# A gated recurrence with the next unit's beginning dealt out one step a level and the last unit's end from the third level on

### Which function is being tuned?

```
def hgrn2_scan(q, v, z, lb, s0, reverse):
    f = lb + (1.0 - lb) * jax.nn.sigmoid(z)
    k = split_heads(1.0 - f, HG_HEADS)
    log_f = split_heads(jnp.log(f), HG_HEADS)
    ...                                  # reversed in time for the second direction
    o, s = gla_chunkwise(q, k, v, log_f, s0)

# S_t = diag(f_t) S_{t-1} + k_t^T v_t ;  o_t = q_t S_t   (per head)
def step(state, inp):
    qi, ki, vi, gi = inp
    bcum = jnp.cumsum(gi, axis=2)
    o_inter = einsum('bhtk,bhkv->bhtv', qi * exp(bcum), state)
    decay = exp(where(incl, bcum[t] - bcum[s], -inf))
    scores = einsum('bhtk,bhsk,bhtsk->bhts', qi, ki, decay)
    o_intra = einsum('bhts,bhsv->bhtv', scores, vi)
    state = state * exp(blast) + einsum('bhsk,bhsv->bhkv', ki * exp(blast - bcum), vi)
```

### Which lines change?

The beginning's first step is split in two (`Keys` on GpSimd, `Floor` on VectorE and ScalarE). Each level takes one step of the next unit's beginning (levels 0 to 4); the end of the last unit takes one step at levels 2 and 3 and two at levels 4, 5 and 6. The filler starts at the first level of each head, with the modulation ahead of the projection, at 1.5 pieces a level in the first layer and 1.1 (1.2 before) in the second. The tables of functions are written one entry to a line; apart from `Floor` they hold what they held.

```diff
@@ class Recurrent: begin
         yield [Keys(self, u)]
+        yield [Floor(self, u)]
         yield [LogSums(self, u)]
@@ run
         first = list(self.begin(0, 0))
-        yield first[0] + first[1] + [MakeMasks(self)] + first[2] + first[3]
+        yield first[0] + first[1] + first[2] + [MakeMasks(self)] + first[3] + first[4]
...
         def between(n):
-            if n + 1 < len(units):
-                yield from self.begin(*units[n + 1])
-            if n:
-                yield from self.end(*units[n - 1])
+
+            begin = self.begin(*units[n + 1]) if n + 1 < len(units) else iter(())
+            end = None
+            for lv in range(LEVELS):
+                piece = list(next(begin, []))
+                if lv >= 2 and n:
+                    end = end or self.end(*units[n - 1])
+                    for _ in range(1 if lv < 4 else 2):
+                        piece += next(end, [])
+                yield piece
 
         def filler_of(hc):
+            yield from beside[hc]()
             if hc + 1 < HGH:
                 yield from self.project(hc + 1)
-            yield from beside[hc]()
...
-            if lv == 2 * (n % 2) and n < len(units):
+            if lv == 0 and n < len(units):
                 others = between(n)
-            for _ in range(2):
-                yield next(others, [])
-            if n % 2 or lv >= 2:
-                owed += 1.5 if self.sides == 2 else 1.2
-                while owed >= 1:
-                    owed -= 1
-                    yield next_piece(filler)
+            yield next(others, [])
+            owed += 1.5 if self.sides == 2 else 1.1
+            while owed >= 1:
+                owed -= 1
+                yield next_piece(filler)
...
-def vector_keys(k, dve, st):
+def vector_floor(k, dve, st):
...
-def scalar_log_sums(k, act, st):
+def scalar_floor(k, act, st):
```

More of the change, by code:

```diff
@@ L2668 @@
 Keys = namedtuple("Keys", "m u")
+Floor = namedtuple("Floor", "m u")
 LogSums = namedtuple("LogSums", "m u")
@@ L3525 @@
 TENSOR = {
[L3526 to L3532, removed]
+    Half: tensor_half,
+    Tokens: tensor_tokens,
+    Root: tensor_root,
+    Vectors: tensor_vectors,
+    RowTurn: tensor_row_turn,
+    TurnIn: tensor_turn_in,
+    TurnOut: tensor_turn_out,
+    StickScores: tensor_stick_scores,
+    StickTurn: tensor_stick_turn,
+    StickValues: tensor_stick_values,
+    DilScores: tensor_dil_scores,
+    DilTurn: tensor_dil_turn,
+    DilValues: tensor_dil_values,
+    Spread: tensor_spread,
+    ModSlab: tensor_mod_slab,
+    ModColumns: tensor_mod_columns,
+    DftRows: tensor_dft_rows,
+    DftCols: tensor_dft_cols,
+    Rope: tensor_rope,
+    DiffScores: tensor_diff_scores,
+    DiffTurn: tensor_diff_turn,
+    DiffValues: tensor_diff_values,
+    SubNorm: tensor_sub_norm,
+    SamePairs: tensor_same_pairs,
+    LevelPairs: tensor_level_pairs,
+    EndTurn: tensor_end_turn,
+    EndSums: tensor_end_sums,
+    EndOut: tensor_end_out,
     HeadRoot: tensor_head_root,
@@ L3535 @@
 VECTOR = {
[L3536 to L3544, removed]
@@ L3545 @@
-    EndStates: vector_end_states, EndOut: vector_end_out, HeadOut: vector_head_out, SplitY: vector_split_y,
-    FfGate: vector_ff_gate, FfUp: vector_ff_up,
+    Copy: vector_copy,
+    Square: vector_square,
+    Scaled: vector_scaled,
+    Rest: vector_rest,
+    NormedX: vector_normed_x,
+    Begin: vector_begin,
+    Vectors: vector_vectors,
+    RowRoots: vector_row_roots,
+    RowScaled: vector_row_scaled,
+    StickScores: vector_stick_scores,
+    StickSums: vector_stick_sums,
+    SplitOut: vector_split_out,
@@ new lines @@
+    DilScores: vector_dil_scores,
+    MixLeast: vector_mix_least,
+    MixGaps: vector_mix_gaps,
+    MixWeigh: vector_mix_weigh,
+    MixSum: vector_mix_sum,
+    Merge: vector_merge,
+    AddTo: vector_add_to,
+    UpA: vector_up_a,
+    UpV: vector_up_v,
+    SetUp: vector_setup,
+    ModRow: vector_mod_row,
+    ModColumns: vector_mod_columns,
+    AdaScaled: vector_ada_scaled,
+    AdaRest: vector_ada_rest,
+    NormedY: vector_normed_y,
+    AddedX: vector_added_x,
+    Rope: vector_rope,
@@ new lines @@
+    DiffScores: vector_diff_scores,
+    DiffMix: vector_diff_mix,
+    SubNorm: vector_sub_norm,
+    Gated: vector_gated,
+    MakeMasks: vector_make_masks,
+    Floor: vector_floor,
+    LogSums: vector_log_sums,
+    LevelDecays: vector_level_decays,
+    SameMasked: vector_same_masked,
+    LogKeys: vector_log_keys,
+    LevelQueries: vector_level_queries,
+    LevelMasked: vector_level_masked,
+    EndDecays: vector_end_decays,
+    EndStates: vector_end_states,
+    EndOut: vector_end_out,
@@ L3547 @@
+    HeadOut: vector_head_out,
+    SplitY: vector_split_y,
+    FfGate: vector_ff_gate,
+    FfUp: vector_ff_up,
 }
 SCALAR = {
-    Prepare: scalar_prepare, Copy: scalar_copy, Square: scalar_square, Root: scalar_root, Scaled: scalar_scaled,
-    Begin: scalar_begin, RowSquare: scalar_row_square, RowRoots: scalar_row_roots, RowScaled: scalar_row_scaled, StickScores: scalar_stick_scores, StickSums: scalar_stick_sums, SplitOut: scalar_split_out,
-    DilScores: scalar_dil_scores, MixNear: scalar_mix_near, MixGaps: scalar_mix_gaps, MixSum: scalar_mix_sum,
@@ L3552 @@
[L3552 to L3555, removed]
+    Prepare: scalar_prepare,
+    Copy: scalar_copy,
@@ new lines @@
+    Square: scalar_square,
+    Root: scalar_root,
+    Scaled: scalar_scaled,
+    Begin: scalar_begin,
+    RowSquare: scalar_row_square,
+    RowRoots: scalar_row_roots,
+    RowScaled: scalar_row_scaled,
+    StickScores: scalar_stick_scores,
+    StickSums: scalar_stick_sums,
+    SplitOut: scalar_split_out,
+    DilScores: scalar_dil_scores,
+    MixNear: scalar_mix_near,
+    MixGaps: scalar_mix_gaps,
+    MixSum: scalar_mix_sum,
+    Gate: scalar_gate,
+    Merge: scalar_merge,
+    UpA: scalar_up_a,
@@ L3556 @@
+    UpV: scalar_up_v,
+    SetUp: scalar_setup,
+    AdaScaled: scalar_ada_scaled,
+    DiffExp: scalar_diff_exp,
+    DiffMix: scalar_diff_mix,
+    SubNorm: scalar_sub_norm,
+    Gated: scalar_gated,
+    Floor: scalar_floor,
+    LogKeys: scalar_log_keys,
+    LevelDecays: scalar_level_decays,
+    EndGaps: scalar_end_gaps,
+    EndDecays: scalar_end_decays,
+    HeadRoot: scalar_head_root,
+    SplitY: scalar_split_y,
+    FfGate: scalar_ff_gate,
     FfUp: scalar_ff_up,
@@ L3558 @@
 GPSIMD = {
-    Prepare: gpsimd_prepare, StickSums: gpsimd_stick_sums,
-    AddedX: gpsimd_added_x, Rope: gpsimd_rope, Keys: gpsimd_keys, LevelDecays: gpsimd_level_decays,
+    Prepare: gpsimd_prepare,
+    StickSums: gpsimd_stick_sums,
+    AddedX: gpsimd_added_x,
+    Rope: gpsimd_rope,
+    Keys: gpsimd_keys,
+    LevelDecays: gpsimd_level_decays,
     EndGaps: gpsimd_end_gaps,
@@ L3563 @@
 SYNC = {
-    Prepare: sync_prepare, LoadX: sync_load_x, BeginRest: sync_begin_rest, SpreadRows: sync_spread_rows, LoadRows: sync_load_rows, LoadDft: sync_load_dft, LoadRope: sync_load_rope,
-    LoadMasks: sync_load_masks, Store: sync_store,
+    Prepare: sync_prepare,
+    LoadX: sync_load_x,
+    BeginRest: sync_begin_rest,
+    SpreadRows: sync_spread_rows,
+    LoadRows: sync_load_rows,
+    LoadDft: sync_load_dft,
+    LoadRope: sync_load_rope,
+    LoadMasks: sync_load_masks,
+    Store: sync_store,
 }
```

### Where does the old version spend its time?

One profiled execution on the slowest core, in us unless ns is written; L12 is line 12 of the kernel. 1 busy time (PEld: TensorE's weight loads), 2 busy tenths in 40 slices (PEclk: granted clock), 3 DMA queues, 4 the chain that ended last, 5 costly groups with the idle time before them and its releaser, 6 DMA issues. The chain is left out here.

```text
span 4201.7 us, 54042 instructions
## 1 busy us (share of the span) xinstructions
PE 3795.5 (90%) x21794; PEld 3180.0 (76%) x21794; DVE 1500.3 (36%) x2882; ACT 1431.8 (34%) x2476; POOL 1373.8 (33%) x1212
## 2 busy tenths in 40 slices
PE   8989999999899999887888788999977888778999
PEld 7767888887679887765777577888875677767887
DVE  3334422243253223434544444111142444443113
ACT  4344422343444223244332233211132533333222
POOL 3313444443144444110333122332322133333443
PEclk9999999999999999887888889999999888889999
DMA  3142223222322322100211411211112011111322
GB/s 120 57 135 83 98 91 100 91 71 71 122 100 91 103 98 81 62 21 1 76 50 56 151 51 37 69 66 61 66 36 67 16 41 31 41 41 56 105 91 71
DMA packets 312762, 301.56 MB, mean 72 GB/s; under 512 B 6794, under 2 KB 309956, under 8 KB 312004
## 3 DMA queue, kind: packets, MB, share of 16 engines
q1 hardware_dynamic: 312036, 297.85, 21.6%
q10 hardware_dynamic: 480, 0.26, 0.0%
HBM read 293.90 MB, written 2.10 MB: 70 GB/s over the span
## 5 line engine op out<-in xcount | busy, mean ns | idle before, releaser
L545 POOL TENSOR_TENSOR w_lo<-w_raw,w_hi 128x512 fp32r<-128x512 f32 (+1 forms) x928 | 1096.3, 1212 | 2320.6 <-ACT w_hi L186 2320.6
L707 PE MATMUL banks<-b_h,w_hi 128*128 128x512 f32 (+1 forms) x1728 | 629.3, 364 | 8.0 <-DVE b_h L2198 6.3
L708 PE MATMUL banks<-b_h,w_hi 128*128 128x512 f32 (+1 forms) x1728 | 613.3, 355 | 0.0
L709 PE MATMUL banks<-b_h,w_lo 128*128 128x512 f32 (+1 forms) x1728 | 613.2, 355 | 0.0
L186 ACT ACTIVATE w_hi<-w_raw 128x1024 fp32r<-128x1024 f32 (+1 forms) x480 | 421.5, 926 | 386.7 <-PE banks L709 297.3
L707 PE MATMUL banks<-a_h,w_hi 128*128 128x512 f32 (+1 forms) x1312 | 510.4, 389 | 4.8 <-POOL w_lo L545 4.8
L709 PE MATMUL banks<-a_h,w_lo 128*128 128x512 f32 (+1 forms) x1312 | 506.5, 386 | 0.0
L708 PE MATMUL banks<-a_h,w_hi 128*128 128x512 f32 (+1 forms) x1312 | 502.3, 383 | 0.0
L707 PEld LDWEIGHTS banks<-b_h,w_hi 128*128 128x128 f32 x1728 | 338.0, 196 | 61.2 <-ACT b_h L186 11.9
L708 PEld LDWEIGHTS banks<-b_h,w_hi 128*128 128x128 f32 x1728 | 337.7, 195 | 49.4 <-issue 2.3
L709 PEld LDWEIGHTS banks<-b_h,w_lo 128*128 128x128 f32 x1728 | 337.2, 195 | 47.8
(11 more groups left out here) (339 smaller groups left out, 6974.3 us busy)
## 6 DMA issues: line engine op xcount, KB each, us to landing
w_raw<-w_in SPq DMA_DIRECT2D x48, 1024.0 KB, 5.2
w_raw<-w_mod SPq DMA_DIRECT2D x48, 1024.0 KB, 5.3
w_raw<-w_up SPq DMA_DIRECT2D x44, 1024.0 KB, 5.0
w_raw<-w_ffn_in SPq DMA_DIRECT2D x40, 1024.0 KB, 5.1
w_raw<-w_in SPq DMA_DIRECT2D x40, 512.0 KB, 3.7
w_raw<-w_down SPq DMA_DIRECT2D x16, 1024.0 KB, 4.8
w_raw<-w_ffn_out SPq DMA_DIRECT2D x16, 768.0 KB, 4.1
w_raw<-w_ffn_out SPq DMA_DIRECT2D x16, 640.0 KB, 3.8
```

The lines of the kernel that those rows point to most:

```text
L545: pool.engine.tensor_tensor(slab.home[1][:, flat], k.raw[slab.n % 2][:, flat], slab.home[0][:, flat].bitcast(F32), ALU.subtract).then_inc( ...
L707: nc.tensor.matmul(out, w_hi, x_hi, start=first, stop=False)
L708: nc.tensor.matmul(out, w_hi, x_lo, start=False, stop=False)
L709: return nc.tensor.matmul(out, w_lo, x_hi, start=False, stop=last)
```

### How fast was the old version?

| | us |
|---|---|
| median of 3 runs | 4196.85 |
| lowest and highest | 4193.78, 4212.29 |
| the profiled execution, its own time | 4202.97 |
| its span in the profile | 4201.7 |
| TensorE (PE) busy | 3795.5 (90%) |
| VectorE (DVE) busy | 1500.3 (36%) |
| ScalarE (ACT) busy | 1431.8 (34%) |
| GpSimd (POOL) busy | 1373.8 (33%) |

### Did it help?

Change in run time: -0.97%.

| | before | after |
|---|---|---|
| median, us | 4199.18 (4193.78 to 4212.29, 4 runs) | 4161.26 (4153.62 to 4165.5, 4 runs) |
| ratio, 95% interval | | 0.9903 [0.9875, 0.9931] |
| the profiled execution, its time and span | 4202.97, 4201.7 | 4153.62, 4152.3 |
| TensorE busy | 3795.5 | 3767.9 |

The kernel became about 38 us faster, and the forecast was 4162 us.

What follows compares the result with a forecast made beforehand. TensorE, with its fixed instruction order, sets the pace of the second block's two recurrences (830 us, 169 idle). 4197 - 20 (keys) - 15 (level products) - 5 (clock) + 5 (late decays, held buffer) = 4162 us, range 4125 to 4200.

Steps and rivals of the forecast that it cites:

- a gain of 40: Both layers of the second block: 20 us from key waits, 15 from level-product waits, 5 from granted clock.
- a cost of 5: Key decays finished only a level or two before first use, and a spare buffer held one level longer: about 5 us.
- The waits for keys, 20 us: Beginning of a unit: TensorE's waits for GpSimd's keys, 17.0 us first layer, 6.3 second; about 20 of 23.3 go.
- The waits of the level products, 15 us of 41: Levels with too little between them, now given projections from a head's first level: 15 of 41 us go.
- A little granted clock, 5 us: TensorE in both recurrences: a little granted clock may come back as the thin stretch shortens, perhaps 5 us.
- The end keeps its waits and costs little: End of a unit: steps stay in the same pairs, so waits of 26.9, 17.6 and 15.0 us should stay.
- The forecast's strongest danger: Slabs at heads' first levels keep the thin stretch long at low clock; longer-held buffer stalls level decays: about 4225 us.
- What the sum put at nothing: Modulation slabs, short on TensorE, at a head's first levels: named within the 4225 us danger, without a term in the sum.

### Why was the prediction right in its total and wrong in most of its terms?

The measured time, 4161.26 us, is the forecast of 4162. The gain has two causes that add. The main one, by the medians, is the next unit's beginning, dealt out one step a level: alone it made the kernel 29 us faster (4170.56 us, ratio 0.9918). The filler from the first level of a head on, alone, gave 16 us by the medians and about 25 by the ratio (4183.08 us, 0.9940); the intervals of the two overlap, so which is larger is not shown beyond doubt. Both together gave 63 (4139.08 us, ratio 0.9844), and the end's new place takes 22 of them back. The forecast had a gain of 40 and a cost of 5; two errors, in the gain and in the cost, nearly cancelled, and that the total came out so close is luck.

**The waits for keys, 20 us.** This term held. From the first keys of each layer to its output projection, TensorE waited 29.0 us for them before and 11.9 after, all of it at the first unit of each layer: 17.1 us less (the 23.3 us from which the forecast took its 20 left out 5.7 at the first unit of the second layer). But it is not the heart of the gain: with the keys alone moved one level ahead these waits went just so, and the kernel gained only 12 us by the medians (4189.9 us, ratio 0.9961). Nor does it belong to the beginning alone: with the new filler alone they fell to 15.6 us.

**The waits of the level products, 15 us of 41.** This was too high. They fell from 40.7 to 34.4 us: from 24.7 to 12.1 in the second layer, but in the first they rose from 16.0 to 22.3. The forecast took these waits for levels with too little between them; 21.7 of the 22.3 us are four waits with another cause. Three of 4.23 us come at a level whose queries (L3071) stand on VectorE behind the gate of the next head, a piece of the filler (L2916 and L2927, with ScalarE's part between). One of them (start, us, engine, line, operation, idle time before it; "issue" names no releaser, the queries end just before):

```profile
2093.32 1.02 DVE L2927 TENSOR_TENSOR b_r_g<-b_r_g,banks 128x512 f32<-128x512 f32 x2 [1.78 <-ACT b_r_g L186]
...
2094.79 0.55 DVE L3071 TENSOR_TENSOR b_u<-b_u,b_r_q 128x384 f32<-128x384 f32 x1
...
2095.44 2.90 PE L3082 MATMUL banks<-b_u 128*128 128x128 f32 x12 [4.23 <-issue]
```

The fourth, 8.96 us in the last head, follows a level's decays that stand on GpSimd behind 4.93 us of work on the output projection's weights (L545). With the end put back to its old place the level products waited 5.2 us in the first layer, but the gate had not become free: there it stood ahead of the states (L3182), and TensorE waited for the outputs, again three times:

```profile
2085.41 1.02 DVE L2927 TENSOR_TENSOR b_r_g<-b_r_g,banks 128x512 f32<-128x512 f32 x2 [1.79 <-ACT b_r_g L186]
...
2089.73 0.77 PE L3205 MATMUL banks<-b_r_f,b_u 128*128 128x128 f32 x2 [4.41 <-DVE b_u L3182]
```

**A little granted clock, 5 us.** This is the term that was mis-sized most: with the same matmuls TensorE's busy time fell by 22.8 us, 19.2 of them in the second layer. The group of the level products in that layer, first before and then after (busy us and mean ns of one matmul, then the idle time before them), shows it:

```profile
L3076 PE MATMUL banks<-b_u 128*128 128x128 f32 x448 | 74.2, 320 | 25.1 <-issue 18.7 <-DVE b_u L3065 6.0
```

```profile
L3082 PE MATMUL banks<-b_u 128*128 128x128 f32 x448 | 69.1, 307 | 12.2 <-issue 9.1 <-DVE b_u L3071 3.0
```

The same 448 matmuls became shorter, while the granted clock of the layer's recurrence rose from 0.82 to 0.86, a mean of its two levels, 1.2 and 2.4 GHz. A second trace of the kernel before showed 0.82 and, in that layer's recurrence, 274.8 us busy again. The Trainium skill ("TensorE: Matmul & The Clock Gate", section "What's actually happening") says that a gate passes TensorE's clock by how busy the engine has been lately. The trace after the change agrees so far: idle time fell by 17.3 us while the clock rose from 0.82 to 0.86. But the sum of the idle time does not decide it. With the new filler alone TensorE stood idle 78.4 us in that layer, more than the 74.1 before, and its clock was 0.86 and its busy time 18.5 us shorter all the same. So which waits cost the clock stays open; no run moved the clock by itself. The forecast priced the idle time and let the clock be a remainder; in the second layer the clock was worth as much as the waits.

**The end keeps its waits and costs little.** This is the step that failed. The pairs of the end (turns and sums, states and outputs) did stay together, but their place did not stay neutral. Before, the turns and sums of a unit stood at the fourth or, in every other unit, at the sixth level; now nearly all stand at the fifth. With the end alone put back the kernel took 4139.08 us, 22 less. What the new place did shows in the wait of TensorE's sums. Four pairs of traces differ in the place of the end alone:

| filler, layer | sums waited, old place and new, us | length of the layer's recurrence, us |
|---|---|---|
| before's, first | 21.2, 26.0 | 464.5, 466.3 |
| before's, second | 16.2, 27.6 | 323.1, 333.1 |
| new, first | 10.6, 22.9 | 444.1, 457.6 |
| new, second | 27.0, 27.3 | 315.9, 314.3 |

Where the sums waited 11 us or more longer, the layer took 10 us or more longer, and nowhere else. The trace of the change shows the way; it was not tried alone. At the fifth level the last two steps of a beginning now stand ahead of the turned keys' copies. On VectorE after the change, with TensorE's sums behind it (start, us, engine, line, operation, idle time before it):

```profile
2073.42 1.17 DVE L3025 TENSOR_TENSOR b_u<-b_u,b_r_f 128x768 f32<-128x768 f32 x1 [1.80 <-ACT b_u L186]
2074.52 1.01 DVE L3005 TENSOR_TENSOR b_u<-banks,b_gla 128x512 f32<-128x512 f32 x2
2075.45 0.54 DVE L765 COPY b_u<-banks 128x384 f32<-128x384 f32 x1
...
2076.25 1.35 PE L3162 MATMUL banks<-b_r_v,b_u 128*128 128x128 f32 x10 [3.39 <-DVE b_u L765]
```

The turns were done at 2072.9 (L3148, started at 2072.04, 0.82 us), and the copy L765 came behind 2 us of the next unit's log keys and first scores; TensorE stood 3.39 us. Of the 22.9 us that the sums waited in the first layer after the change, 18.9 were for VectorE's copy. The Trainium skill ("PSUM — Partial Sum Buffer", section "Engine vs sequencer instructions") calls VectorE's queue strictly first in, first out; the rows agree.

The rest came out nearly even in the first layer. Level products and outputs together waited 27.2 us after the change and 26.0 with the end put back: the gate's three waits moved from the outputs to the level products. TensorE's idle time differs by 10.1 us in all and its busy time by 3.4, together the 13.5 us of the length.

The forecast's strongest danger, slabs at the low clock and a buffer held one level longer that stalls the level decays (4225 us), did not come. GpSimd's level decays waited 116.7 us in all in the first layer after the change, and 128.3 with the end put back, where the buffer is held a level less; with the end's own decays it is 142.1 and 131.8. None of the four long waits of the level products goes back to a missing buffer in the rows.

**What the sum put at nothing.** The modulation slabs, moved ahead of the projection to the thin first levels of a head, wait 21.2 us in place of 9.6 (for DMA 9.8 in place of 1.9). The forecast named them as a danger and gave them no term. These 11.6 us are a part of why the first layer gave 10.4 us and the second, which has no modulation, 36.5; no run moved the slabs alone.

### What carries over to other kernels?

Where one engine runs a fixed order and others feed it, a chain of small dependent steps is best dealt out one step to a level, with the engine's long work between; count for it not only the waits that go, but also the clock that the engine may regain, in the second layer as much again. Move one chain at a time and measure each: here beginning and filler alone are 22 us faster than the change that moves the end as well. Before a step is moved, ask what stands ahead of it on each engine at its new place, and what comes to stand behind it: a gate of the filler cost TensorE three waits of over 4 us at either place of the end, once at the outputs and once at the level products.

### What did the runs show of the hardware that was not expected?

The granted clock of a stretch came again with the order of the instructions: 0.82 in two traces of the same order, 0.86 and 0.88 in orders with the same matmuls, with about 19 us of 277 us busy less. Two schedules can so differ in matmul time itself, not in idle time alone. And the clock did not follow the idle time's sum: the stretch had 0.82 with 74.1 us idle, 0.86 with 78.4 and 0.85 with 74.0.
